# A hybrid encoder step on eight cores: memory pieces set between the mixer groups of the opening, and the second norm's rows transposed by DMA from tile 3 on

## What was changed

- The eight memory pieces `mk`, `mv` are read between the mixer's pieces, and each mixer group is followed by two `kv` stages. The loads of the memory rows, the sample group's keys and values and the memory output weights are issued at other stages.
- The output projection's order over the tiles differs, and the transposes of ln1 lie among the q stages.
- The stages of tile 2 begin earlier in the opening's feed-forward part (EARLY_PART).
- From tile 3 on `x2t` is a DMA transpose issued by ScalarE, without TensorE and without the copy from a bank; the first products and `Tb` wait for it. The planner gives it no TensorE cost, 0.15 on ScalarE and 6.0 until it lands. The other transposes stay on TensorE.
- `x16` has three buffers. `Bss`, `wT_s` and `identf` lie in another buffer's space, and the q weight's copies wait until they have been read.
- The conv state leaves by DMA in its transposed form.

```diff
-MEMORY = ["mk00", "mk01", "mk10", "mk11", "mv00", "mv01", "mv10", "mv11", "q00", "q01", "q10", "q11"]
+OPENING = ["v0", "v1", "x0", "b0", "mk00", "mk01", "x1", "b1", "mk10", "mk11", "x2", "b2", "mv00", "mv01", "x3", "b3", "mv10", "mv11",
+           "o00", "o01", "o10", "o11", "q00", "q01", "q10", "q11"]
...
-EARLY_PART = 0.3
+EARLY_PART = 0.05
...
-        x16 = [T("x16_%d" % i, [128, D], BF16) for i in range(2)]
+        x16 = [T("x16_%d" % i, [128, D], BF16) for i in range(3)]
...
         cflat = hflat.bitcast(F32)
+        Bss = cflat[:, 0:256].rearrange("p (h i) -> p h i", h=4)
+        wT_s = hflat[0:64, 512:768].rearrange("p (h i) -> p h i", h=4)
+        identf = cflat[:, 384:512]
...
+                return fps.at(S, "o", 0, 0) if n < NOPEN and name[1] == "0" else full(u).at(u, "o", int(name[1]), 3)
...
+            if kind == "o" and u in (1, S) and k[2] == 0:
+                return ["o00", "o01"] if u == S else []
...
+                if u in (1, None):
+                    ORDER += [(("kv", 0, m // 2, m % 2, int(u is None)), 0.0)]
         for n in range(2):
-            for u, ns in ((0, 4), (S, 1), (1, 4)):
+            for u, ns in ((S, 1), (0, 4), (1, 4)) if n else ((0, 4), (1, 4), (S, 1)):
                 for s in range(ns):
                     ORDER += [(("o", u, n, s), 0.0)] + (norm_steps(u, "ln1", s, False) if n else [(("st", u, "ln1", s, 0), 1.3)])
-        turns = [(0, 0), (0, 1), (0, 2), (0, 3), (S, 0), (1, 0), (1, 1), (1, 2), (1, 3)]
+                if n and u == 0:
+                    ORDER += [(("x16", S, "ln1", 0), 0.0), (("x1t", S, 0), 0.0), (("x16", 0, "ln1", 0), 0.5)]
+        turns = [(0, 0), (0, 1), (0, 2), (0, 3), (1, 0), (1, 1), (1, 2), (1, 3)]
 
         def turning(kind, li, i):
             x = [((kind,) + turns[i], 0.0)]
             return x + ([(("x16", turns[i + 2][0], li, turns[i + 2][1]), 0.5)] if i + 2 < len(turns) else [])
 
-        for w in range(2):
-            for n in range(2):
-                ORDER += [(("kv", 0, w, n, mc), 0.0) for mc in range(2)]
-                if w == 0 and n == 1:
-                    ORDER += [(("x16", 0, "ln1", 0), 0.0), (("x16", 0, "ln1", 1), 1.0)]
-                    for i in range(5):
-                        ORDER += turning("x1t", "ln1", i)
-                elif w == 1 and n == 0:
-                    for i in range(5, 9):
-                        ORDER += turning("x1t", "ln1", i)
+        ORDER.append((("x16", 0, "ln1", 1), 0.5))
         for dh in range(2):
             for rh in range(2):
                 ORDER += [(("q", S, dh, rh), 0.0), (("wq", 0, dh, rh, 0), 0.0), (("wq", 0, dh, rh, 1), 0.0)]
+                ORDER += [x for i in range(2) for x in turning("x1t", "ln1", dh * 4 + rh * 2 + i)]
...
+        def moved(u):
+
+            return u not in (S, 0, 1, 2)
+
         def turned(u, li, s):
 
+            if li == "ln2" and moved(u):
+                return d_x2[s].at(u)
...
+                        if c == 0 and moved(t):
+                            e.wait_ge(*d_x2[0].at(t))
+                            e.wait_ge(*d_x2[1].at(t))
+                        elif c == 0:
...
-                elif kind == "tail":
-                    for w, (h, nr, v) in enumerate(((halo_s, 4, S), (halo_p, 2, u))):
-                        e.wait_ge(*s_hout.at(v, 3))
-                        b = BM.take(w, "tail")
-                        room(BM, w, "tail")
-                        for m in range(4):
-                            r = e.transpose(b[0:nr, m * 128:(m + 1) * 128], h[:, m, 0:nr], identf[:])
-                        r.then_inc(*mps.up(w, "tail"))
...
-                    e.wait_ge(*s_x2T.at(t, "x2t", 3))
+                    if moved(t):
+                        for s in range(4):
+                            e.wait_ge(*d_x2[s].at(t))
+                    else:
+                        e.wait_ge(*s_x2T.at(t, "x2t", 3))
...
+                elif kind == "x2t" and moved(u):
+                    s = stg[2]
+                    if s == 0:
+                        e.wait_ge(*fps.at(u - 1, "gu", 10, 4))
+                    e.wait_ge(*s_x16.at(u, "ln2", s))
+                    e.dma_start_transpose(out=x2T[:, :, s * 128:(s + 1) * 128], in_=x16[xi(u, "ln2", s) % 3][:].bitcast(FP16)).then_inc(*d_x2[s].up(u))
...
-                    if i >= 2:
-                        e.wait_ge(*turned(*NORMED[i - 2]))
-                    x = x16[i % 2][0:SP, :]
+                    if i >= 3:
+                        e.wait_ge(*turned(*NORMED[i - 3]))
+                    x = x16[i % 3][0:SP, :]
...
+                    e.dma_start(out=memT.rearrange("p k t -> p (k t)"), in_=memt).then_inc(*d_mem.up())
...
-                if stg == ("o", 0, 0, 0):
-                    e.dma_start(out=memT.rearrange("p k t -> p (k t)"), in_=memt).then_inc(*d_mem.up())
-                elif stg == ("kv", 0, 0, 0, 1):
+                if stg == ("o", 0, 0, 3):
                     for b in range(2):
                         e.dma_start(out=KTs[b].rearrange("p k t -> p (k t)"), in_=ckt[b]).then_inc(*d_ck[b].up())
-                elif stg == ("kv", 0, 0, 1, 1):
+                elif stg == ("o", 1, 1, 3):
                     for h in range(2):
                         e.dma_start(out=wmo[:, h * 4:(h + 1) * 4, :].rearrange("p c n -> p (c n)"), in_=w_mo[h]).then_inc(*d_wmo.up(*(() if h else (0,))))
-                elif stg == ("kv", 0, 1, 0, 1):
+                elif stg == ("o", 1, 0, 3):
                     e.wait_ge(*full(1).at(1, "sg", 3))
...
-                        e.wait_ge(*s_copy.at(w, "tail"))
-                        e.dma_start(out=cvp_o if w else cvs_o, in_=x16[w][0:nr, :].bitcast(F32)).then_inc(*d_out.up("tail", w))
+                    for w, (o, h, v) in enumerate(((cvs_o, halo_s, S), (cvp_o, halo_p, LAST))):
+                        e.wait_ge(*s_hout.at(v, 3))
+                        e.dma_start(out=o, in_=h[:].rearrange("p m r -> p (m r)")).then_inc(*d_out.up("tail", w))
```

More of the change, by code:

```diff
@@ L126, in cost @@
         return 1.73 if stg[3] < 2 else 1.3
+    if stg[0] == "x2t" and stg[1] not in ("S", 0, 1, 2):
+        return 0.0
     if stg[0] == "pd":
@@ L314, in spent @@
         return 0.69 if stg[3] in (2, 5, 4) else 0.02
+    if engine == "scalar" and stg[0] == "x2t" and stg[1] not in ("S", 0, 1, 2):
+        return 0.15
     return SPENT[engine].get(stg[0], 0.1)
 def landing(name):
-    return 14.0 if name[:4] == "d_xt" else 4.0 if name[:2] == "d_" else 0.0
+    return 14.0 if name[:4] == "d_xt" else 6.0 if name[:4] == "d_x2" else 4.0 if name[:2] == "d_" else 0.0
 def plan(journal, when, fixed=None):
@@ L430, in program @@
     b_ss = din("b_s_sample", [1, 256])
-    w_open = din("w_open", [len(PIECES[:14] + MEMORY), 128, 2048])
+    w_open = din("w_open", [len(OPENING), 128, 2048])
     w_mo = din("w_mem_o", [2, 128, 4096])
@@ L441, in program @@
     mv_o = dout("mem_v_prompt_t", [128, 2048])
-    cvp_o = dout("conv_prompt", [2, 512])
-    cvs_o = dout("conv_sample", [4, 512])
+    cvp_o = dout("conv_prompt_t", [128, 8])
+    cvs_o = dout("conv_sample_t", [128, 16])
     sv_o = dout("sgu_v_sample", [64, 512])
@@ L477, in program @@
         Bsb = T("Bsb", [128, 4, 128], F32)
-        Bss = T("Bss", [128, 4, 64], F32)
         wT = T("wT", [128, 4, 128], BF16)
-        wT_s = T("wT_s", [64, 4, 64], BF16)
-        identf = T("identf", [128, 128], F32)
         identb = T("identb", [128, 128], BF16)
@@ L606, in program @@
         d_mem = sig("d_mem", 16)
+        d_x2 = [sig("d_x2%d" % i, 16) for i in range(4)]
         d_c = [sig("d_c%d" % i, 16) for i in range(6)]
@@ L628, in full @@
             return fps if u in (S, 1) else mps
-        OPEN = PIECES[:14] + MEMORY + PIECES[14:]
+        OPEN = OPENING + PIECES[14:]
         NOPEN = len(OPEN)
@@ L654, in mdone @@
             if k == "o":
-                return full(u).at(u, "o", int(name[1]), 3)
+                return fps.at(S, "o", 0, 0) if n < NOPEN and name[1] == "0" else full(u).at(u, "o", int(name[1]), 3)
             return full(u).at(u, "sc" if k == "a" else "g", int(name[1]), 3)
@@ L848, in program @@
         COPIED = [stg for stg, _ in ORDER if stg[0] in ("x1t", "x2t")]
-        for i, stg in enumerate(COPIED[2:]):
+        for i, stg in enumerate(COPIED[3:]):
             w = ("x16", stg[1], "ln1" if stg[0] == "x1t" else "ln2", stg[2])
@@ L932, in cxi @@
             return GROUPED.index((u, m)) % 2
-        NORMED = [(0, "ln1", s) for s in range(4)] + [(S, "ln1", 0)] + [(1, "ln1", s) for s in range(4)]
+        NORMED = [(S, "ln1", 0)] + [(u, "ln1", s) for u in (0, 1) for s in range(4)]
         NORMED += [(S, "ln2", 0)] + [(u, "ln2", s) for u in (0, 1) for s in range(4)]
@@ L1090, in tensor_program @@
                     e.wait_ge(*s_x16.at(u, "ln1", stg[2]))
-                    turn8(pool, key, x16[xi(u, "ln1", stg[2]) % 2][0:SP, :], SP, identb, ps, BF16)
-                elif kind == "x2t":
+                    turn8(pool, key, x16[xi(u, "ln1", stg[2]) % 3][0:SP, :], SP, identb, ps, BF16)
```

(36 more changed lines are left out.)

## What the kernel has to compute

```python
def _layer(x, conv_prev, mem_k, mem_v, sgu_fn, ...):
    z = x @ w_in                                       # 1024 -> 2560
    u, v, gb, gc, xin = split(z)                       # 512 columns each
    v = layernorm(v per head of 128)
    a_out = sgu_fn(u, v, w_s, b_s)                     # u * (W_s @ v + b) in blocks of 128 rows
    cx = gc * xin
    conv = causal depthwise width-3 of [conv_prev, cx] # conv_state = its last two rows
    mix = concat([a_out, gb * conv]) @ w_out
    x = layernorm(ALPHA * x + mix)                     # "ln1"
    q = x @ w_q
    p = softmax(q @ mem_k.T / 16)                      # 4 heads of 256, 256 memory rows
    x = layernorm(ALPHA * x + (p @ mem_v) @ w_mem_o)   # "ln2"
    f = (silu(x @ w_gate) * (x @ w_up)) @ w_down       # 1024 -> 2816 -> 1024
    return layernorm(ALPHA * x + f), conv_state, v     # "ln3"

mk = mem_prompt @ w_mem_k; mv = mem_prompt @ w_mem_v   # the prompt group's memory
```

## Baseline

| | before |
|---|---|
| median of the timed runs | 3291.65 us |
| the profiled execution's own time | 3287.9 us |
| its span on the slowest core | 3286.1 us |
| TensorE (PE) busy | 3095.1 us, 94% |
| VectorE (DVE) busy | 2397.9 us, 73% |
| ScalarE (ACT) busy | 1224.3 us, 37% |
| GpSimd (POOL) busy | 952.2 us, 29% |
| DMA | 757.85 MB, mean 231 GB/s |
| PE on the chain that ended last | 80% |

### Profiler output for the unedited kernel

One profiled execution on the slowest core, in us unless ns is written; L12 is line 12 of the kernel. 1 busy time (PEld: TensorE's weight loads), 2 busy tenths in 40 slices (PEclk: granted clock), 3 DMA queues, 4 the chain that ended last, 5 costly groups with the idle time before them and its releaser, 6 DMA issues.

```text
span 3286.1 us, 66235 instructions; the slowest of 8 cores (3262.4 to 3286.1 us)
## 1 busy us (share of the span) xinstructions
PE 3095.1 (94%) x19939; PEld 1878.9 (57%) x20240; DVE 2397.9 (73%) x4472; ACT 1224.3 (37%) x2386; POOL 952.2 (29%) x914
## 2 busy tenths in 40 slices
PE   6959899889999999999999999999999999999997
PEld 3434344346666575756656575756657575756664
DVE  3737344687787877777787877777787877777785
ACT  2155111034435243433435243433435243434432
POOL 2211000013333232332334232333334233333332
PEclk9989888999999999999999999999999999999998
DMA  9776587747787877878787877878787877878676
GB/s 201 140 143 138 101 167 160 207 156 243 237 266 230 264 262 242 287 226 278 243 261 237 264 254 248 278 234 276 241 263 240 259 260 251 272 238 275 220 256 206
DMA packets 224966, 757.85 MB, mean 231 GB/s; under 512 B 25128, under 2 KB 35177, under 8 KB 222960
## 3 DMA queue, kind: packets, MB, share of 16 engines
q1 hardware_dynamic: 211952, 701.03, 65.3%
q0 software_dynamic: 12672, 52.57, 10.6%
HBM read 728.19 MB, written 77.87 MB: 245 GB/s over the span
## 4 chain that ended last, share of the span: by engine, by line
PE 80%; issue 6%; DVE 5%; DMA 4%; ACT 2%; POOL 2%; DVEq 0%; SPq 0%; ACTq 0%; POOLq 0%
PE bank L1310 24%; PE bank L1352 13%; PE bank L1058 12%; PE bank L1084 7%; PE bank L1225 7%; PE bank L1185 5%; PE bank L1239 4%; PE bank L1269 3%; DMA mring<-w_open 2%; PE bank L981 2%; PE bank L1045 2%; DVE snap L1368 1%; POOL snap L1991 1%; DVE xres L1518 1%; DMA fring<-w_gate_up 1%
## 5 line engine op out<-in xcount | busy, mean ns | idle before, releaser
L1310 PE MATMUL bank<-x2T,fring 128*128 128x256 f16 x4928 | 618.8, 273 | 15.1 <-ACT snap L1702 9.6
L1991 POOL TENSOR_TENSOR snap<-snap 128x512 f32<-128x512 f32 x336 | 435.3, 1299 | 635.8 <-DVE snap L1368 532.1
L1702 ACT ACTIVATE snap<-bank 128x512 f32<-128x512 f32 (+1 forms) x632 | 373.8, 594 | 510.8 <-PE bank L1310 452.2
L1310 PEld LDWEIGHTS bank<-x2T,fring 128*128 128x128 f16 x4928 | 477.9, 98 | 106.9 <-issue 19.5
L1310 PE MATMUL bank<-Tb,fring 128*128 128x256 f16 x3696 | 473.6, 273 | 3.8 <-DVE Tb L1368 1.4
L1985 POOL TENSOR_TENSOR mvl<-mvl,mhalf 128x1 f32<-128x1 f32 (+1 forms) x195 | 250.1, 1283 | 726.6 <-DVE mvl L1504 725.2
L1058 PE MATMUL bank<-xT,mring 128*128 128x512 bf16 x1801 | 433.1, 381 | 10.0 <-ACT vb L1748 3.6
L1352 PE MATMUL bank<-fring,hT 128*128 128x512 f16 x1848 | 426.5, 379 | 2.0 <-DVE xres L1379 0.8
L1310 PEld LDWEIGHTS bank<-Tb,fring 128*128 128x128 f16 x3696 | 360.9, 98 | 86.6 <-issue 5.5
L1379 DVE SCALAR_TENSOR_TENSOR xres<-xres,bank 128x512 f32<-128x512 f32 x384 | 259.2, 684 | 204.8 <-PE bank L1225 89.4
L1368 DVE TENSOR_TENSOR snap<-bank,snap 128x512 f32<-128x512 f32 x462 | 313.0, 685 | 107.2 <-ACT snap L1702 80.4
(11 more groups left out here) (180 smaller groups left out, 3590.1 us busy)
## 6 DMA issues: line engine op xcount, KB each, us to landing
fring<-wscG SPq DMA_DIRECT2D x532, 512.0 KB, 5.6
mring<-wscM SPq DMA_DIRECT2D x308, 512.0 KB, 6.0
fring<-wscD SPq DMA_DIRECT2D x196, 512.0 KB, 6.0
fring<-wscD SPq DMA_DIRECT2D x98, 384.0 KB, 4.7
xres<-x_prompt SPq DMA_DIRECT2D x64, 512.0 KB, 9.5
y_prompt<-xres SPq DMA_DIRECT2D x64, 512.0 KB, 6.1
xT<-x_prompt_t POOLq DMA_DIRECT2D x30, 512.0 KB, 11.6
mring<-w_open POOLq DMA_DIRECT2D x26, 512.0 KB, 12.4
```

The lines of the kernel that those rows point to most:

```text
L1310: r = e.matmul(b[:, mat * 256:(mat + 1) * 256], lhsT=w[:, k * 256 + mat * 128:k * 256 + (mat + 1) * 128], rhs=x[:, k, :], start=(fresh and ...
L1702: e.activation(out=out, in_=in_, func=AF.Copy, scale=scale).then_inc(*s.up(*key))
L1991: e.tensor_tensor(out=snap[:, q, 1, 0:nf, :], in0=snap[:, q, 1, 0:nf, :], in1=snap[:, q, 0, 0:nf, :], op=ALU.mult).then_inc(*s_gu.up(t, p, q))
```

## Measured

Run time went up by 0.67%.

The changed kernel took 3323.4 us at the median of its executions and the kernel before 3293.3 us in the same rounds. The ratio of their times is 1.0067, 95% interval [1.0044, 1.009], 22 us slower, where 45 us faster was forecast. (In some executions of either kernel one die has a lower clock for most of the time; every ratio here leaves them out and is formed over the others, called undisturbed, so it isn't that of the two medians.)

The account below looks back on a forecast made before the run. The prediction took TensorE as the bound from tile 3 on, and TensorE held by weight pieces in the opening. Gains of 22 + 8 + 23 less 8 made 45 us, 3292 to about 3246 us, range 3205 to 3295.

Parts of the forecast that it names:

- The 52 groups of transposes taken off TensorE: From tile 3 on, DMA transposes take 52 groups off TensorE at 0.44 us each: 23 us gained.
- the copies that vanish are mostly off the path: On ScalarE, the copies that vanish with TensorE's transposes were called mostly off the path; no separate size was given.
- 8 us for late rows and more DMA traffic: Ahead of a tile's first products, transposed rows arrive later, and DMA engines carry 13 MB more: 8 us lost.
- The forecast's own strongest way to the slower side: In 13 tiles, slow DMA transposes or long ScalarE issues delay evictions and weight pieces: 8 us each, 104 us, giving 3343.
- the memory pieces set between the mixer groups: In the opening, 140 to 240 us, earlier reading of memory pieces recovers 22 of TensorE's 39 idle us.
- the earlier start of tile 2's stages: In the opening's weaving, it may give back 8 us of the 11.8 us wait for gate and up weights.
- The slack that the forecast counted: In the opening, slack at 120 to 150 us fills with earlier reads; DMA share was 0.53 from 120 to 140 us.
- The forecast's last subtraction: At the end of the sum for the whole kernel: 3292 - 45 = about 3246 us.

## Looking back

### Why the prediction was wrong

**Forecast and result.** The changed kernel was forecast 45 us faster. It was measured 22 us slower, ratio 1.0067 [1.0044, 1.009].

**The main cause: the DMA transposes as ScalarE issues them, between the copies that free TensorE's banks.** With these transposes alone put into the old kernel it became 25 us slower (1.0077 [1.0048, 1.0107]); with them issued by SyncE, and all else as in the changed kernel, it was no slower than before (0.9958 [0.9914, 1.0002]). The stretch from tile 2's first product to the last tile's block differences, here the main part, took 2400 us before the change, 2417 in the changed kernel and 2390 to 2392 with SyncE as the issuer. TensorE's wait for the v copies was 1.3 us before, 24.1 to 31.5 us a core in the changed kernel and 12.9 us with SyncE as the issuer. It was 12.9 us too where ScalarE still issued the transposes, but the last two row copies of a tile and their issues were held back until the v copies were done; the main part then took 2390.5 to 2406.9 us.

This is one hand-over of the changed kernel, the worst of core 1: ScalarE, then TensorE (start, us, what, idle before and its releaser).

```profile
1829.36 1.50 ACT L1762 ACTIVATE vb<-bank,rsv 128x128 bf16<-128x128 f32 x4 [2.83 <-PE bank L1055]
1830.74 1.07 ACT L1710 ACTIVATE x<-xres 128x1024 f16<-128x1024 f32 x1
1831.88 6.19 ACTq L1731 DMA_TRANSPOSE x2T<-x  x1
1838.18 1.50 ACT L1762 ACTIVATE vb<-bank,rsv 128x128 bf16<-128x128 f32 x4 [6.37 <-issue]
```

```profile
1831.01 1.89 PE L1068 MATMUL bank<-xT,mring 128*128 128x512 bf16 x8 [0.65 <-ACT vb L1762]
1839.83 3.57 PE L1068 MATMUL bank<-xT,mring 128*128 128x512 bf16 x8 [6.93 <-ACT vb L1762]
```

The issue holds ScalarE 6.19 us here, the next v copy starts behind it, and TensorE needs that copy's bank. The median of the 52 issues is 1.24 us, and an ordinary hand-over, two tiles on, has an issue of 1.60 us and a wait of TensorE of 2.34 us:

```profile
L1731 ACTq DMA_TRANSPOSE x2T<-x x52: 1232/1244/6189, 880.9 to 3142.9; - x52
```

```profile
2210.68 1.60 ACTq L1731 DMA_TRANSPOSE x2T<-x  x1
2212.38 1.50 ACT L1762 ACTIVATE vb<-bank,rsv 128x128 bf16<-128x128 f32 x4 [1.78 <-issue]
```

```profile
2214.03 3.33 PE L1068 MATMUL bank<-xT,mring 128*128 128x512 bf16 x8 [2.34 <-ACT vb L1762]
```

The planner had it at 0.15. The busy row of ScalarE hides this, as an issue isn't counted as busy: it says 45 us less.

The second price stands in the same rows: behind the wait eight matmuls take 3.57 us, where the eight before it took 1.89. The windows of core 1 show the clock:

```profile
1825.00:1835.00 10.00, 7.24 (x33) 2.94 (x31) 9.25 (x38) 3.50 (x6) 5.43 (x4) 1.00 1.11 156
1835.00:1840.00 5.00, 0.17 (x1) 0.14 (x2) 1.88 (x4) 1.82 (x5) 0.18 (x1) 0.54 0.99 204
1840.00:1845.00 5.00, 5.00 (x13) 1.77 (x12) 0.85 (x2) 3.35 (x10) 1.18 (x3) 0.50 1.29 164
1845.00:1850.00 5.00, 5.00 (x23) 2.16 (x22) 1.21 (x2) 0.33 (x1) 0.00 (x0) 0.93 0.93 236
```

(A row has the busy times of TensorE, its weight loads, VectorE, ScalarE and GpSimd, then the granted clock, the DMA share and GB/s.) TensorE is idle for 6.93 us, and the granted clock falls to 0.50, the 1.2 GHz level, and comes back to 2.4 GHz within 10 us. Of the other hand-overs, with idle times of 2 us, several on each core have it too: every core of the changed kernel shows six to nine slices of 20 us at 0.84 to 0.96 between 880 and 3120 us, all at hand-overs, and the kernel before none. A slice at 0.91 is 0.09 x 20 = 1.8 us lost, an estimate that takes TensorE as the bound all through it; added up this way core 1 has 12 us of it, and the eight cores have 11 to 15.

The sum for core 1's main part, from rows: 2400.7 us before, less 52 x 0.44 = 22.9 for the transposes, plus 31.5 - 1.3 = 30.2 of idle time, plus 12.2 for the clock, is 2420.2; measured 2418.7. With SyncE as the issuer: 2400.4 - 22.9 + 12.9 - 1.3 = 2389.1; measured 2390.0 on the core whose waits these are.

**Step by step.**

- The 52 groups of transposes taken off TensorE, at 0.44 us each, were to give 23 us on the bounding engine: the sums above close with it to 1.5 us.
- **The step that failed: the work put on ScalarE in place of the transposes' copies.** The forecast said that the copies that vanish are mostly off the path, and counted nothing for the 52 issues that replace them. No TensorE wait of the kernel before names those copies. But an issue of 1.24 us stands where a copy of 1.02 us did, and at another time: the copy came behind the v copies of the next tile; the issue, tied to no TensorE stage, ran as soon as its rows were ready, and that was between two v copies.
- The forecast took off 8 us for late rows and more DMA traffic: the loss was 39 us of the main part, and nearly all of another kind. The rows landed in 6.2 us at the median, VectorE's block differences waited for them at most 4.3 us in all on a core, and TensorE for the block differences at most 5.8 us where it was 1.4 before. The DMA share behind 945 us rose from 0.78 to 0.83 without a DMA wait of TensorE. The loss came by the issue (11 to 19 us of waits a core, and the clock's 11 to 15), and, as far as the rows show, by a new order of the v stages under the transposes' planned cost of zero (12.9 us of waits where 1.3 were; no run tried the old order with the DMA transposes).
- The forecast's own strongest way to the slower side, that the DMA transpose holds ScalarE's issue for long and evictions come late in each of 13 tiles, was the true mechanism, left out of the sum and with its size off: priced at 8 us a tile, while the main part ended 16 + 23 = 39 us over what the transposes' work alone would have made it, 3 us in each of 13 tiles.
- 22 us were to come from the memory pieces set between the mixer groups, and 8 us from the earlier start of tile 2's stages: mis-sized. Up to tile 2's first product the changed kernel took 729 us where the kernel before took 737, on cores without a long stretch at a clock of 0.81, a gain of 8 us; with the opening's part of the change alone the kernel was 13 us faster (0.9961 [0.9924, 0.9998]). Waits of core 1 in the opening, before and in the changed kernel:

```profile
PE bank L1121 <- DMA mring<-w_open: 13.6, 2, 8.4
PE bank L1108 <- DMA mring<-w_open: 13.2, 3, 5.5
PE bank L981 <- ACT x L1702: 12.2, 8, 2.9
```

```profile
PE bank L991 <- ACT x L1710: 16.7, 11, 2.8
...
PE bank L1118 <- DMA mring<-w_open: 7.6, 2, 4.7
PE bank L1094 <- DMA mring<-w_open: 7.2, 1, 7.2
...
PE bank L1068 <- ACT xin L1710: 4.7, 2, 4.3
PE bank L1068 <- DMA mring<-w_open: 4.1, 1, 4.1
```

The waits for the memory and q pieces fell from 26.8 to 7.6 us, as meant, but waits for the output projection's pieces and for the mixer's own came in, 11.3 us. Two windows of core 1, before and in the changed kernel (busy us of TensorE, its weight loads, VectorE, ScalarE, GpSimd; clock, DMA share, GB/s):

```profile
100.00:120.00 20.00, 19.16 (x122) 9.30 (x121) 11.98 (x23) 3.70 (x7) 2.04 (x8) 1.00 0.76 178
140.00:240.00 100.00, 60.56 (x448) 40.33 (x447) 44.47 (x81) 42.96 (x73) 20.31 (x24) 0.83 0.74 138
```

```profile
100.00:120.00 20.00, 7.73 (x44) 3.39 (x41) 5.48 (x12) 1.66 (x4) 3.17 (x10) 0.67 1.03 204
140.00:240.00 100.00, 80.32 (x528) 45.05 (x526) 65.41 (x119) 46.56 (x88) 21.06 (x24) 0.88 0.73 159
```

From 140 to 240 us TensorE is busy 20 us more, nearly what the forecast counted, but from 80 to 140 us it is busy 14 us less (57.5 us before, 43.4 after). The free DMA time had been at 120 to 160 us; the added pieces were wanted at 80 to 120 us, where the DMA share went to 1.01 and 1.03. The slack that the forecast counted lay behind the place where the pieces went. The early start gave nothing: with it undone the four cores without a long stretch at 0.81 reached tile 2's first product at 721 to 726 us, some 6 us earlier than in the changed kernel (one profiled execution of each), and the kernel as a whole was no faster (1.0087 [1.0048, 1.0126] against the kernel before).
- The forecast's last subtraction, 3292 less 45, gives 3247 and not 3246 us; this has no bearing on the outcome.

**What stays open.** The ratios of the two parts of the change, each put alone into the kernel before, are 1.0077 (the transposes) and 0.9961 (the opening). They multiply to 1.0038, and 1.0067 was measured; the intervals leave room for both. Also, the mean span of cores without a stretch at 0.81 differs by only 7 us between the two profiled executions (3268.5 and 3275.9 us), while the ratio says 22. In eleven of the changed kernel's twelve undisturbed executions the slowest core had a mean clock of 0.960 to 0.970; its profiled one, with 0.978, is the twelfth. The slowest core of the kernel before had 0.964 to 0.981 in 35 such executions. So the changed kernel's slowest core seems to meet more time at a low clock than the kernel before's, and no profile here shows where or why.

### What to carry to other kernels

Here the engine that issued a DMA transpose was held for the time of the issue, 1.24 us at the median, which the profile shows as a queue's row and not as busy time. Look up that duration before moving work from a copy to a transfer, and place the issue behind the copies that free another engine's buffers, or on an engine that copies nothing. When a stage's cost in a planner becomes zero, the order of its neighbours can change as well; compare the orders around it. Slack is only worth something where the moved work lands: here the free DMA time lay at 120 to 160 us, and the moved pieces were wanted at 80 to 120 us.

### What the runs showed of the hardware

- The issue of a DMA transpose of 128 x 1024 in 16 bits, buffer to buffer, held its sequencer 1.24 to 1.25 us at the median on ScalarE (the changed kernel's eight cores) and 1.23 to 1.61 us on SyncE, and up to 6.19 us on ScalarE around 1832 us, where the DMA share was 1.11.
- These transfers are dear for their bytes. Their queue took 3.1% of the engines' time for 13.64 MB, 0.23% a MB, and the queue of the weights 66.4% for 701.03 MB, 0.095% a MB: 2.4 times as much. They landed in 6.2 us at the median with 256 KB (core 1), the gate and up weights' pieces in 5.6 us with 512 KB. The Trainium skill, "Advanced Engine Details and Errata", section X-Bar Transpose (TRN2), says that transposing DMAs are as fast as regular ones; here the measurement differs, and it decides.
- The clock's stretches at 0.81 took two or four cores of a die together. In the profile of the kernel before they took cores 6 and 7 from 380 to 520 us, while cores 4 and 5 of the same die had 1.00 over that time; the openings of cores 6 and 7 took 754 and 749 us against a mean of 737, 12 to 17 us more. All four cores of a die had 0.81 from 400 to 480 us in three other kernels: cores 0 to 3 with the opening's part of the change alone and with SyncE as the issuer, cores 4 to 7 with the v copies first. The Trainium skill, "TensorE: Matmul & The Clock Gate", Part 1, names a peak-current limiter that takes a whole die to 13/16 of the clock, 81%, once three of its cores run dense matmuls. The level agrees; that the whole die goes together held in those three profiles and not in that of the kernel before.
